# Three of eight residual tiles go from DVE to Pool, and the squares take a new order

**Trace summary.** One profiled execution on the slowest core, in us unless ns is written; L12 is line 12 of the kernel. 1 busy time (PEld: TensorE's weight loads), 2 busy tenths in 40 slices (PEclk: granted clock), 3 DMA queues, 4 the chain that ended last, 5 costly groups with the idle time before them and its releaser, 6 DMA issues.

```text
span 1166.9 us, 19329 instructions
## 1 busy us (share of the span) xinstructions
PE 1057.0 (91%) x6916; PEld 744.4 (64%) x6916; DVE 813.4 (70%) x1310; ACT 559.8 (48%) x1145; POOL 243.7 (21%) x392
## 2 busy tenths in 40 slices
PE   3789999999869999999879997889989599999995
PEld 1456556665637777777557864546667377777774
DVE  6897895988587878854573577765545778887534
ACT  3221122122566667654462426754455477766542
POOL 3265554560001122100010122014410012111000
PEclk9799989999989999999989997889999799999998
DMA  8866868777843444244602530017883244343441
GB/s 355 330 199 196 306 232 322 283 246 287 342 145 107 172 156 144 101 149 149 243 7 107 190 134 19 1 60 242 270 302 121 72 144 145 145 145 105 157 151 45
DMA packets 52530, 205.03 MB, mean 176 GB/s; under 512 B 7250, under 2 KB 36050, under 8 KB 41810
## 3 DMA queue, kind: packets, MB, share of 16 engines
q1 hardware_dynamic: 49362, 195.40, 46.4%
q0 software_dynamic: 3072, 8.39, 2.4%
HBM read 199.39 MB, written 4.38 MB: 175 GB/s over the span
## 4 chain that ended last, share of the span: by engine, by line
PE 78%; DVE 13%; ACT 3%; SPq 2%; DMA 2%; issue 2%; DVEq 0%; ACTq 0%
PE PS L489 17%; PE PS L498 17%; PE PS L501 16%; PE PS L676 8%; DVE space L1478 4%; PE PS L530 3%; PE PS L914 3%; DVE wk_sb L1478 3%; PE PS L705 2%; PE PS L541 2%; DVE rinv L1482 1%; PE PS L831 1%; PE PS L658 1%; PE PS L867 1%; PE PS L881 1%
## 5 line engine op out<-in xcount | busy, mean ns | idle before, releaser
L498 PE MATMUL PS<-space_rounded,lo 128*128 128x320 bf16 x1344 | 389.4, 309 | 3.9 <-DVE lo L1478 3.9
L501 PE MATMUL PS<-space,ring 128*128 128x320 bf16 x1344 | 383.1, 300 | 0.0
L1478 DVE TENSOR_TENSOR lo<-ring,space_rounded 128x1024 bf16<-128x1024 f32 (+1 forms) x172 | 205.7, 1200 | 197.9 <-ACT space_rounded L1016 196.2
L489 PE MATMUL PS<-space_rounded 128*128 128x320 f32 x1344 | 294.3, 341 | 21.1 <-DVE space L1478 20.8
L1016 ACT ACTIVATE space_rounded<-ring 128x1024 fp32r<-128x1024 f32 (+1 forms) x172 | 177.1, 1035 | 205.8 <-PE PS L498 203.0
L489 PEld LDWEIGHTS PS<-space_rounded 128*128 128x128 f32 x1344 | 212.8, 190 | 43.0 <-DVE space L1478 26.7
L498 PEld LDWEIGHTS PS<-space_rounded,lo 128*128 128x128 bf16 x1344 | 129.9, 97 | 83.5 <-DVE lo L1478 4.2
L501 PEld LDWEIGHTS PS<-space,ring 128*128 128x128 bf16 x1344 | 132.8, 99 | 39.5
L676 PE MATMUL PS<-space 128*128 128x256 f32 x512 | 115.9, 385 | 0.0
L676 PEld LDWEIGHTS PS<-space 128*128 128x128 f32 x512 | 96.8, 192 | 28.6 <-issue 15.9
L1581 DVE SCALAR_TENSOR_TENSOR space<-space,vec_sb 128x336 f32<-128x336 f32 x176 | 91.7, 565 | 1.8 <-ACT space L1058 0.6
(11 more groups left out here) (225 smaller groups left out, 1384.5 us busy)
## 6 DMA issues: line engine op xcount, KB each, us to landing
ring<-w_mod SPq DMA_DIRECT2D x22, 2048.0 KB, 9.1
ring<-w_up SPq DMA_DIRECT2D x22, 2048.0 KB, 8.1
ring<-w_down SPq DMA_DIRECT2D x16, 1408.0 KB, 5.9
space<-pool_cmp SPq DMA_DIRECT2D x128, 128.0 KB, 2.8
ring<-w_mod_kv SPq DMA_DIRECT2D x4, 2048.0 KB, 10.4
ring<-w_kv SPq DMA_DIRECT2D x3, 2048.0 KB, 9.1
ring<-w_glu SPq DMA_DIRECT2D x2, 2048.0 KB, 8.4
space<-w_mod SPq DMA_DIRECT2D x2, 2048.0 KB, 17.0
```

What stands on the lines that cost most here:

```text
L489: pe.matmul(out, wr[:, p % SPLIT, at:at + P], src[0][:, k, :], start=start, stop=False)
L498: mm = pe.matmul(out, lo[:, p % SPLIT, at:at + P], src[1][:, k, :], start=False, stop=False)
L501: return pe.matmul(out, ring_hi[:, n % RING, P * tile:P * tile + P], src[2][:, k, :], start=False, stop=stop)
L1478: return dve.tensor_tensor(out, a, b, op)
```

**Old kernel.**

| what | value |
|---|---|
| time, median of 3 runs | 1170.57 us (1168.14 to 1170.71) |
| the profiled execution's own time | 1168.65 us |
| its span in the trace | 1166.9 us |
| PE busy | 1057.0 us (91%) |
| DVE busy | 813.4 us (70%) |
| ACT busy | 559.8 us (48%) |
| POOL busy | 243.7 us (21%) |
| chain that ended last | PE 78%, DVE 13%, ACT 3% |
| line 541 (sums of the squares of x), share of the chain | 2% |
| rinv (line 1482), share of the chain | 1% |

**Reference program.**

```python
def rms_norm(x, g):
    x32 = x.astype(jnp.float32)
    y = x32 * lax.rsqrt(jnp.mean(x32 * x32, axis=-1, keepdims=True) + EPS)
    return (y * g.astype(jnp.float32)).astype(x.dtype)
...
        out, conv_state = conv_ffn(h, p['ffn_w_up'][layer], p['ffn_conv_w'][layer], p['ffn_conv_b'][layer],
                                   p['ffn_w_down'][layer], prefix)
        convs.append(conv_state)
        x = x + gate[:, None, :] * rms_norm(out, p['norm_post'][layer, 1])
```

**Change tried.** Pool multiplies tiles 5, 6 and 7 of wk by rinv and adds them to x, at all four places, and DVE does tiles 0 to 4. Where squares of x follow, ACT squares the tiles and TensorE sums them in the order 0, 5, 1, 2, 6, 3, 4, 7. The four semaphores `x_done0` to `x_done3` become `x_done` (DVE's adds) and `x_pool` (Pool's), and DVE's reciprocal signals `rinv_in`. The stores at the end wait for both.

```diff
+POOL_FROM = 5
+ADDED = (0, 5, 1, 2, 6, 3, 4, 7)
...
             for k in range(2, KT + 1, 2):
-                sp.wait_ge(S("x_done3"), k)
+                sp.wait_ge(S("x_done"), POOL_FROM * 3 + min(k, POOL_FROM))
+                if k > POOL_FROM:
+                    sp.wait_ge(S("x_pool"), (KT - POOL_FROM) * 3 + k - POOL_FROM)
                 sp.dma_start(dram["out_y"][:, k - 2:k], x[:, k - 2:k]).then_inc(S("out_y"), 16)
...
             def sum_of(r, k):
                 pe.wait_ge(S("sq"), KT * (nth_norm[r] - 1) + k + 1)
-                mm = pe.matmul(PS[:, 7, 0:T], C["ones"], h[:, k, :], start=(k == 0), stop=(k == KT - 1))
+                mm = pe.matmul(PS[:, 7, 0:T], C["ones"], h[:, k if r == 0 else ADDED[k], :], start=(k == 0), stop=(k == KT - 1))
...
-            def squares(src, ready, first, step):
-
-                for k in range(KT):
-                    act.wait_ge(S(ready), first + step * k)
-                    square(src, k)
+            def squares_of_sum(i):
+
+                for k in ADDED:
+                    if k < POOL_FROM:
+                        act.wait_ge(S("x_done"), POOL_FROM * i + k + 1)
+                    else:
+                        act.wait_ge(S("x_pool"), (KT - POOL_FROM) * i + k - POOL_FROM + 1)
+                    square(x, k)
...
-            pool.wait_ge(S("x_done0"), KT)
+            def added(r, i):
+
+                pool.wait_ge(S("gate_prompt"), KT * nth_dense[r])
+                pool.wait_ge(S("rinv_in"), nth_dense[r])
+                if r == 1:
+                    pool.wait_ge(S("x_in"), 32)
+
+                def normed(k):
+                    pool.tensor_tensor(wk[:, k, :], wk[:, k, :], rinv, ALU.mult).then_inc(S("x_scaled"), 1)
+
+                normed(POOL_FROM)
+                for k in range(POOL_FROM, KT):
+                    if k + 1 < KT:
+                        normed(k + 1)
+                    pool.wait_ge(S("x_scaled"), (KT - POOL_FROM) * i + k - POOL_FROM + 1)
+                    pool.tensor_tensor(x[:, k, :], x[:, k, :], wk[:, k, :], ALU.add).then_inc(S("x_pool"), 1)
+
+            added(1, 0)
+            pool.wait_ge(S("x_done"), POOL_FROM * 1)
             ffn(0)
-
-            pool.wait_ge(S("x_done1"), KT)
+            added(3, 1)
+            pool.wait_ge(S("x_done"), POOL_FROM * 2)
...
-            pool.wait_ge(S("x_done2"), KT)
+            added(6, 2)
+            pool.wait_ge(S("x_done"), POOL_FROM * 3)
             ffn(1)
+            added(8, 3)
...
             def inverse(r):
                 dve.wait_ge(S("root"), nth_norm[r])
-                link(dve.reciprocal(rinv, rroot))
+                ins = dve.reciprocal(rinv, rroot)
+                if r in nth_dense:
+                    post(ins, "rinv_in")
+                else:
+                    link(ins)
...
                 ready = normed(0)
-                for k in range(KT):
-                    following = normed(k + 1) if k + 1 < KT else None
+                for k in range(POOL_FROM):
+                    following = normed(k + 1) if k + 1 < POOL_FROM else None
                     dve.wait_ge(S("dve_chain"), ready)
-                    post(tt(x[:, k, :], x[:, k, :], wk[:, k, :], ALU.add), f"x_done{i}", own=(k == KT - 1))
+                    post(tt(x[:, k, :], x[:, k, :], wk[:, k, :], ALU.add), "x_done", own=(k == POOL_FROM - 1))
                     ready = following
```

More of the change, by code:

```diff
@@ L1090, in _ @@
             act.activation(silc, silc, ACT.Silu).then_inc(S("silc"), 1)
-            squares(x, "x_in", 16, 0)
+            act.wait_ge(S("x_in"), 16)
+            for k in range(KT):
+                square(x, k)
             act.wait_ge(S("phases"), 2)
@@ L1179, in _ @@
             high_parts()
-            squares(x, "x_done0", 1, 1)
+            squares_of_sum(0)
             root(2)
@@ L1186, in _ @@
             high_parts()
-            squares(x, "x_done1", 1, 1)
+            squares_of_sum(1)
             root(4)
@@ L1316, in _ @@
             high_parts()
-            squares(x, "x_done2", 1, 1)
+            squares_of_sum(2)
             root(7)
```

**Estimate beforehand.** The prediction took TensorE's unbroken matmul runs to bound the three sums, and the last add and store tail the end: 1170.57 - 1.4 + 0.6 = 1169.8 us, range 1167.0 to 1173.0.

**Outcome.** Run time went up by 1.3%.

The changed kernel takes 1183.69 us (median of 4 runs, 1182.87 to 1185.04) beside 1169.36 us for the kernel before (4 runs, 1165.79 to 1170.71). The ratio is 1.013, with a 95% interval from 1.0114 to 1.0147: slower by about 14.3 us between the medians. The ratios in this text compare all runs of the two kernels and differ a little from the quotient of the medians. The profiled execution has a span of 1183.3 us. Lines 541 and 1478 of the kernel before are lines 545 and 1507 now.

A forecast was written before the change was run, and what follows sets the result against it.

The forecast's parts named there:

- four places: Behind each dense stage whose output is normed, gated and added to x: GLU, first MLP, output projection, second MLP.
- the three roots: Behind GLU, first MLP and output projection, each root waits for TensorE's sum of squares; 0.6 us lost in all.
- the end of the kernel: Behind the second MLP, without a sum: last add at about 5.0 instead of 6.5 us, 1.4 us gained.
- the overlap: Behind each reciprocal, DVE's ten operations take 4.1 us beside Pool's six, 4.8 us; tile 7 ready after 5.0 us.
- Pool's price: Pool's operation on each tile, 1.27 us at 512 columns, was estimated at 0.8 us for 320 columns.
- 0.2 us at each sum: At the three sums, tile 5 second comes at about 2.55 instead of 2.1 us; TensorE may pause up to 0.4.
- the tail behind the last add: At the kernel's end, the store's tail, 1164.23 to 1166.9 us, moves with the last add.
- TensorE is as slow as the supply: At the three sums, 16 matmuls run unbroken, 6.53 to 7.20 us; little of the 1.5 us lies on the path.
- The clearest way to be slower: Pool takes twice the estimate beside DVE: tile 7 at 10 us, time 1182.7 us; chance of slower 0.15.

**Why the prediction was wrong, and where it was right.**

**Main cause.** The forecast was 1169.8 us, no change, and the kernel took 1183.7, 14.3 more than before. DVE and Pool do not work side by side on these operations. Each DVE operation reads two operands from SBUF, each Pool operation reads SBUF as well, and they take turns: a step on either engine costs 1.07 us, DVE's 0.41 us and 0.66 us of Pool's. DVE's ten operations took 8.1 us where its sixteen had taken 6.5. With Pool started after DVE, DVE went back to 0.41 us and Pool to 0.82; with DVE's second operand moved to PSUM both ran at once at these speeds, and all tiles were done after 5.1 us. Pool memsets, which read nothing, cost DVE nothing, while products on memory that nobody else used raised DVE's operation from 0.48 to 1.14 us. The Trainium skill states this rule: by "SBUF — State Buffer", section "Who interferes with whom", a DVE instruction with two SBUF inputs contends with a GpSimd instruction that reads SBUF, and not with one that only writes it. These runs agree: 1.14 us beside products, 0.48 beside memsets. And where only one of DVE's operands was in SBUF, its operation took 0.48 us beside Pool's operations too. Of the 14.1 us that the four places lost, 7.0 came by way of the order of the squares, 4.2 from the later tiles at the three roots, and 2.9 at the end of the kernel. Only 1.3 us of the end, from the stores, would have come without the turns.

**The step that failed.** It is the overlap. The prediction took Pool's 1.27 us for 512 columns, scaled it to 0.8 us for 320, and let DVE's ten operations go on at 0.41 us beside it: 4.1 us for DVE, 5.0 until the last tile. Measured were 1.07 us for each and 8.1 us. Pool's price alone was right (0.82 us). That both prices would stay when the two work at once was assumed, and the row used could not bear it: it gave Pool's time and said nothing of DVE beside it. The trace before held a warning, in the state-space stage. The same small DVE operation there, with its operands in SBUF, without and with Pool at work (timeline of the kernel before; DVE's rows, then Pool's):

```profile
141.96 0.22 DVE L1478 TENSOR_TENSOR space<-space 128x32 f32<-128x32 f32 x1
...
154.84 1.18 DVE L1478 TENSOR_TENSOR space<-space 128x32 f32<-128x32 f32 x1
...
154.68 1.27 POOL L1383 TENSOR_TENSOR x_sb<-space 128x512 f32<-128x512 f32 x1
```

0.22 us alone, 1.18 us when it falls under a Pool product of 1.27 us that had started 0.16 us earlier: it ends 0.07 us after Pool does.

**The order was the second failure, and as dear as all the rest.** The prediction counted 0.2 us at each sum for the tile that was put second. In fact tiles 6 and 7 came from Pool before DVE's tile 2, and the fixed order left them waiting, ACT and TensorE with them. With the order 0, 5, 1, 6, 7, 2, 3, 4 and nothing else changed, the three roots won back 7.0 of 11.2 us, and the distance to the kernel before fell from 14.3 to 5.7 us. Much of that is TensorE's clock. It ran at 0.50 of full speed (the lower of its two levels, 1.2 GHz of 2.4) through most of the broken run, where it had risen during the whole one. Busy times and granted clock in the two stretches behind the GLU, before and then after:

```profile
core 0: us, PE busy (x) PEld busy (x) DVE busy (x) ACT busy (x) POOL busy (x), PEclk, DMA share, GB/s
331.70:336.20 4.50, 4.50 (x10) 2.64 (x11) 4.50 (x12) 2.56 (x6) 0.00 (x0) 0.62 0.01 4
336.20:338.20 2.00, 2.00 (x12) 1.17 (x13) 1.39 (x2) 0.67 (x2) 1.27 (x4) 1.00 0.03 8
```

```profile
333.90:341.00 7.10, 6.34 (x11) 3.52 (x12) 6.20 (x8) 2.99 (x8) 4.69 (x8) 0.50 0.01 2
341.00:343.70 2.70, 2.70 (x10) 1.45 (x12) 0.00 (x0) 0.00 (x0) 0.00 (x0) 0.58 0.00 0
```

With matmuls of constants ahead of the sums, and the change otherwise untouched, the last ten took 2.96 instead of 5.44 us at the first place and the root came at 10.5 instead of 12.9 us, and at 10.5 instead of 12.7 at the second. The order alone had brought these two to 10.8 and 10.2: what the wrong order cost there is a queue of five tiles worked off at the lower clock. The remaining 4.2 us at the three roots go with the later tiles: in the better order the last square still ended 1.6 us later at each place than in the kernel before.

**The end of the kernel.** Predicted as 1.4 us gained, it lost 2.9: 1.6 us because the last add came at 8.1 instead of 6.5 us, the rest because the last two of the four stores now both wait for the fifth tile and the second for the fourth, so that three leave together at the end. The prediction let the tail behind the last add move along unchanged, and this failed apart from the turns: with Pool's work left out, the adds ended 2.4 us earlier and the kernel's end came only 1.1 us earlier. With the split at this place alone the kernel was 1.0027 times as long as before, some 3 us.

**What was right.** The prediction held that at the sums TensorE is as slow as the supply, so that earlier tiles would gain almost nothing. With Pool's share left out altogether (three tiles then stay without the addition), the last square ended 2 us earlier and the three roots came 0.4 us earlier in sum; the ratio to the kernel before was 0.9986. Even with the two engines truly side by side, by way of PSUM, the time stayed level (1.0011), with the end 1.4 us longer. What the prediction did not name is the reason, TensorE's lower clock: with matmuls of constants ahead of the sums on top of the PSUM kernel, the sixteen matmuls behind the GLU took 4.85 instead of 6.05 us, and the three roots came at 7.3 us instead of 8.5 to 9.7. The clearest way to be slower was also named, with 1182.7 us, by Pool at twice its price; the time came out there, but through DVE being slowed by 2.6, not Pool by 2, and through the order. That its number fits is luck. It got a chance of 0.15 without a look for a row that shows both engines at work at once.

**What the runs point to.** With DVE through PSUM and TensorE kept busy ahead of the three sums, and DVE alone behind the last MLP, the time was 0.9964 [0.9951, 0.9978] of the kernel before; the filling alone gave 0.9983 [0.9972, 0.9995].

**What to carry to other kernels.**

Before work is split between DVE and Pool, look for a row in which both are at work on operands in SBUF, and compare it with the same operation alone; if they take turns, the sum of both is the price, and an operand in PSUM is a way out. A consumer that takes pieces in a fixed order can double the price of a wrong guess of who is faster (here 7.0 us by the order, 7.1 by the lateness): derive the order from measured ends. And ask first what an earlier supply is worth, by leaving the work out: here it was 1.6 us. Where pieces leave at the end, such as stores, look at when each becomes ready, and not only at the last.

**What was not expected of the hardware.**

Pool's operation of 320 columns takes 0.82 us when it works behind DVE, but only 0.66 us of it barred DVE; one Pool copy of the same size barred it for 0.25 us. The Trainium skill gives a figure that fits, in "GPSIMD Engine Reference", section "2.1 Instruction dispatch": about 2.5 cycles per element as the floor of a two-input operation, which at the 1.2 GHz of the same page is an estimate of 0.67 us for 320 columns. That this part and the barring time are the same thing is not shown.

In the two kernels that used PSUM behind the last MLP as well, the sync engine waited 2.2 us for TensorE's sequencer at the very end, and 0.2 us in the kernel before and in the one with DVE alone there. What holds the sequencer is open.

At the third place the filling matmuls kept the clock up for the kernels whose tiles came in time (root at 7.3 and 8.1 us), but not for the split as changed (12.2 us, against 10.5 at the other two). There the granted clock was 1.00 until 920 us and 0.52 over the next 2 us, though TensorE had paused in the same way at the second place, where the last ten matmuls took 2.96 us. Only one trace shows this, and the cause is open.
